# One layer of a hybrid decoder: second group's steps merged, moved between engines and placed anew

### Which function is being tuned?

```python
h = rms_norm(x, norm1_g); proj = h @ w_in
q = rms_norm(sb[:, :, 0], sb_q_norm_g); k = rms_norm(sb[:, :, 1], sb_k_norm_g)
sb_o = rms_norm(stick_breaking_attention(q, k, v), sb_out_norm_g)
...
qkv = jax.nn.silu(causal_depthwise_conv(gdn_qkv, conv_w))          # 4 taps
a_mat = jnp.where(lower_strict, einsum('bhnid,bhnjd->bhnij', k_beta, k) * decay_in, 0.0)
t_inv = lax.linalg.triangular_solve(a_mat + eye, eye, left_side=True, lower=True, unit_diagonal=True)
...
x = x + concat([sb_o, gdn_o]) @ w_out
# PEER, for each token and head
v1, i1 = top_k(q1 @ keys1.T, 16); v2, i2 = top_k(q2 @ keys2.T, 16)
top_score, pos = top_k(v1[:, None] + v2[None, :], 16)
expert_id = i1[pos // 16] * 128 + i2[pos % 16]
x = x + (softmax(top_score) * gelu(u_tab[expert_id] @ h2)) @ v_tab[expert_id]
```

### What does the change do?

- Second group: the norms of q, k and the attention output take both tiles in one step. For q and k the first group does so too.
- Convolution (both groups): ScalarE writes the first tap straight from PSUM; VectorE adds the other three.
- Inverse, tiles 2 and 3, levels 1 to 6: a new VectorE step `blk` multiplies the matrix with a mask of the level (built by GpSimd at the start) into a buffer, ahead of x. The x product takes this masked matrix over all 128 columns of a head and ScalarE copies it out. For y the old half is first put into PSUM by an identity product of 256 columns, the y products add onto it, and ScalarE copies the result.
- Places: each step has a cost on TensorE's side and one on VectorE's; `given` puts a step at the first place where neither engine's backlog is above a share, the smallest share with which the list ends by place 213.
- Choosing rows: the two halves of the index arithmetic are one operation each.

```diff
-    norms = {2: ("sn", 2, 1), 3: ("sn", 3, 1), 4: ("sback", 2, 1), 5: ("sback", 3, 1),
-             6: ("sn", 2, 0), 7: ("sn", 3, 0), 8: ("sback", 2, 0), 9: ("sback", 3, 0)}
+    norms = {3: ("sn", 2, 1), 5: ("sback", 2, 1), 6: ("sback", 3, 1), 7: ("sn", 2, 0), 9: ("sback", 2, 0), 10: ("sback", 3, 0)}
     for u in range(12):
         out.append(("proj", 1, u))
         if u in norms:
             out.append(norms[u])
-    out += stick([2, 3]) + [("osn", 2, 0), ("osn", 3, 0), ("ga", 1, 0)]
+    out += stick([2, 3]) + [("osn", 2, 0), ("ga", 1, 0)]
     for u in range(12, NUNIT):
         out.append(("proj", 1, u))
         if 13 <= u <= 24:
@@ -172,27 +171,49 @@
     mixed = [[("mix", t, 0), ("mix", t, 1), ("wo", t, 0), ("wo", t, 1), ("add", t, 0), ("add", t, 1)] for t in (2, 3)]
     for t in (2, 3):
         steps = inverse(t)
-        out += steps[:2] + [("qk", t, 0), ("mv", t, 0), ("mk", t, 0)] + steps[2:10]
-        out += steps[10:] if t == 2 else spread(steps[10:], mixed[0])
+        levels = [steps[2:4]] + [steps[2 + 2 * lv:4 + 2 * lv] + ([("blk", t, lv + 2)] if lv + 2 < NL else []) for lv in range(1, NL)]
+        out += steps[:2] + [("qk", t, 0), ("mv", t, 0), ("blk", t, 1), ("mk", t, 0), ("blk", t, 2)] + sum(levels[:4], [])
+        out += sum(levels[4:], []) if t == 2 else spread(sum(levels[4:], []), mixed[0])
         out += recur(t)
-    out += mixed[1]
-    cost = {"ht": 0.4, "proj": 1.5, "silu": 0.0, "ga": 0.5, "sqr": 0.0, "ss": 0.7, "x": 0.8, "y": 0.8, "add": 0.8, "sn": 0.9, "sback": 0.6, "o": 0.5, "bc": 1.2,
-            "kk": 0.8, "qk": 0.8, "mk": 0.6, "mv": 0.6, "nw": 0.8, "os": 1.2, "on": 1.2, "mix": 0.6, "wo": 2.0}
-    return [(step, cost.get(step[0], 1.0)) for step in out]
-
-
-SCALE_AT, BEGIN, END = 18, 20, 207
+    return out + mixed[1]
+
+
+
+COST = {"ht": (1.0, 0.0), "proj": (3.7, 0.0), "sn": (0.0, 6.0), "sback": (0.7, 0.0), "z": (1.3, 0.0), "r": (1.5, 0.8),
+        "o": (0.5, 0.0), "osn": (0.0, 6.0), "ga": (1.0, 2.0), "ss": (1.0, 4.0), "bc": (2.0, 1.5), "kk": (1.0, 0.8),
+        "qk": (1.0, 1.5), "mv": (0.7, 0.0), "mk": (0.7, 0.0), "blk": (0.0, 0.8), "x": (1.3, 0.0), "y": (3.0, 0.0),
+        "nw": (1.0, 0.0), "vn": (2.3, 0.0), "os": (2.9, 1.5), "on": (0.0, 5.5), "mix": (0.7, 0.0), "wo": (7.2, 0.0), "add": (0.0, 0.8)}
+SCALE_AT, BEGIN, END = 18, 20, 213
+
+
+def used(n):
+
+    dve = 1.3 + (3.1 if n in PART_AT else 0.0) + (2.8 if n % (UH * TOPK) == 1 else 0.0)
+    return 2.0 if n % NQ == NQ - 1 else 0.0, dve
+
+
+def given(share):
+
+    out, n = [], BEGIN
+    late = list(used(n))
+    for step in second_group():
+        cost = list(COST.get(step[0], (0.0, 0.0)))
+        if step[0] == "proj" and unit(1, step[2])[0] in CHANNELS:
+            cost[1] = 1.9
+        while any(c and l > share for c, l in zip(cost, late)):
+            n += 1
+            late = [max(0.0, l - share) + u for l, u in zip(late, used(n))]
+        late = [l + c for l, c in zip(late, cost)]
+        out.append((n, step))
+    return out
 
 
 def places():
 
     at = {}
-    steps = second_group()
     at.setdefault(SCALE_AT, []).append(("xsc", 1, 0))
-    total, done = sum(c for _, c in steps), 0.0
-    for step, c in steps:
-        at.setdefault(BEGIN + int(done / total * (END - BEGIN)), []).append(step)
-        done += c
+    for n, step in next(g for g in (given(2.0 + 0.02 * k) for k in range(200)) if g[-1][0] <= END):
+        at.setdefault(n, []).append(step)
...
-        squares = [at(150.25, SBW), at(182, SBW)]
-        gsq = [at(152.25, GH, TG), at(178, GH, TG)]
+        squares = [at(150.25, GT, SBW), at(182, GT, SBW)]
+        gsq = [at(154.25, GH, TG), at(178, GH, TG)]
...
-        osb_sq = [at(k, SBW) for k in (8, 12, 184, 184)]
+        osb_sq = [at(8, SBW), at(12, SBW), at(182, GT, SBW)]
...
+        def blocks_at(t, lv):
+
+            return (decT, kbT)[lv % 2][t]
...
+            for lv in range(1, NL):
+                z, n = 1 << lv, P >> lv + 1
+                m = blk_mask[:, P >> lv:2 * P >> lv].rearrange("p (b h) -> p b h", h=2)
+                pool.memset(m, -1.0)
+                pool.drain()
+                pool.memset(m[:, :, 0], 0.0)
+                pool.drain()
+                pool.affine_select(out=m, in_=m, compare_op=ALU.is_ge, fill=0.0, base=0,
+                                   pattern=[[-2 * z, n], [0, 2]], channel_multiplier=1)
+                pool.drain()
+                pool.affine_select(out=m, in_=m, compare_op=ALU.is_ge, fill=0.0, base=z - 1,
+                                   pattern=[[2 * z, n], [0, 2]], channel_multiplier=-1)
...
-                        if i:
+                        if i and t >= GT:
+                            if h == 0:
+                                pe.wait_ge(s["blk_rdy"], blk_count(t, i))
+                            mm = pe.matmul(a[:, cols[h]], blocks_at(t, i)[:, h], TI[t][:, h], start=True, stop=True)
+                        elif i:
                             mm = pe.matmul(a[:, half_cols[h]], AT_[t][:, h], half_of(TI[t][:, h], i, 0), start=True, stop=True)
                         else:
                             mm = pe.matmul(a[:, cols[h]], AT_[t][:, h], ident[:], start=True, stop=True)
@@ -699,17 +748,27 @@
                 elif kind == "y":
                     pe.wait_ge(*read("x", t, i))
                     two = 1 <= i < NL - 1
+
+                    onto = i > 0 and t >= GT
                     if two:
                         a = claim("y", t, i)
+                        if onto:
+                            pe.matmul(a[:, 0:GH * P // 2].rearrange("p (m z) -> p m z", z=1 << i), ident[:], halves_of(TI[t], i, 0),
+                                      start=True, stop=False, skip_group_check=True)
                         for h in range(GH):
-                            mm = pe.matmul(a[:, half_cols[h]], TT[t][:, h], half_of(XW[t][:, h], i, 0), start=True, stop=True)
+                            mm = pe.matmul(a[:, half_cols[h]], TT[t][:, h], half_of(XW[t][:, h], i, 0), start=not onto, stop=True,
+                                           skip_group_check=onto)
                         mm.then_inc(filled("y", t, i)[0], 1)
                     b = claim("y", t, i, int(two))
                     if i:
                         pe.wait_ge(*read("y", t, i - 1, int(i > 1)))
+                    if onto:
+                        pe.matmul(b[:, 0:GH * P // 2].rearrange("p (m z) -> p m z", z=1 << i), ident[:], halves_of(TT[t], i, 1),
+                                  start=True, stop=False, skip_group_check=True)
                     for h in range(GH):
                         if i:
-                            mm = pe.matmul(b[:, half_cols[h]], XW[t][:, h], half_of(TT[t][:, h], i, 1), start=True, stop=True)
+                            mm = pe.matmul(b[:, half_cols[h]], XW[t][:, h], half_of(TT[t][:, h], i, 1), start=not onto, stop=True,
+                                           skip_group_check=onto)
...
-                    ins = act.copy(raw[g][n % 2][:, CONV - 1:], ps)
+
+                    ch = CHANNELS.index(name) * GH + 2 * part + k
+                    if n == 0:
+                        act.wait_ge(s["par_in"], 16 * len(pars))
+                        act.wait_ge(s["consts"], 1)
+                    act.copy(raw[g][n % 2][:, CONV - 1:], ps)
+                    if n >= 2:
+                        act.wait_ge(s["silu_done"], n - 1)
+                    act.activation(conv[g][n % 2][:, 0:CONV - 1], halo[:, ch], ACT.Copy, scale=cwc[:, ch, 0:1])
+                    ins = act.activation(conv[g][n % 2][:, CONV - 1:], ps[:, 0:TG - CONV + 1], ACT.Copy, scale=cwc[:, ch, 0:1])
...
-                    act.activation(squares[g], stage["sk" if i else "sq"][g][:, t % GT], ACT.Square).then_inc(s["sq_rdy"], 1)
+                    act.activation(squares[g], stage["sk" if i else "sq"][g], ACT.Square).then_inc(s["sq_rdy"], 1)
...
+                elif kind == "x" and i and t >= GT:
+                    act.wait_ge(*filled("x", t, i))
+                    act.copy(XW[t], heads(bank_for("x", t, i))).then_inc(read("x", t, i)[0], 1)
+                elif kind == "y" and i and t >= GT:
+                    two = i < NL - 1
+                    for slot, dst in enumerate([halves_of(TI[t], i, 0)] * two + [halves_of(TT[t], i, 1)]):
+                        act.wait_ge(*filled("y", t, i, slot))
+                        act.copy(dst, bank_for("y", t, i, slot)[:, 0:GH * P // 2].rearrange("p (m z) -> p m z", z=1 << i)
+                                 ).then_inc(read("y", t, i, slot)[0], 1)
...
-                if n >= 2:
-                    dve.wait_ge(s["silu_done"], n - 1)
-                dve.drain()
-                dve.tensor_scalar(c, r[:, 0:TG], w[:, 0:1], None, ALU.mult)
+                dve.drain()
                 if g == 0:
                     dve.tensor_copy(halo[:, ch], r[:, TG:TG + CONV - 1])
                 for j in range(1, CONV):
-                    dve.drain()
+                    if j > 1:
```

(84 more changed lines are left out.)

### Where does the old version spend its time?

One profiled execution on the slowest core, in us unless ns is written; L12 is line 12 of the kernel. 1 busy time (PEld: TensorE's weight loads), 2 busy tenths in 40 slices (PEclk: granted clock), 3 DMA queues, 4 the chain that ended last, 5 costly groups with the idle time before them and its releaser, 6 DMA issues.

```text
span 1953.3 us, 18406 instructions
## 1 busy us (share of the span) xinstructions
PE 1339.1 (69%) x5996; PEld 701.0 (36%) x5996; DVE 1118.1 (57%) x2951; ACT 248.3 (13%) x479; POOL 985.5 (50%) x1067
## 2 busy tenths in 40 slices
PE   7999888867777664759558646464496465656667
PEld 6898578533445443545315300000071000000001
DVE  3633477575665775677555565657635666576440
ACT  3323211102231221010101000000010000000000
POOL 3000034355555444455456566666646666666664
PEclk9999899886777786678779776666797667667679
DMA  3224256799888897788899899999979999999998
GB/s 137 81 98 195 100 192 247 276 372 350 323 297 315 338 356 272 259 333 288 312 405 385 319 379 344 358 361 362 379 267 365 352 381 369 356 351 358 382 349 314
DMA packets 160080, 599.53 MB, mean 307 GB/s; under 512 B 19056, under 2 KB 19056, under 8 KB 154352
## 3 DMA queue, kind: packets, MB, share of 16 engines
q0 software_dynamic: 147456, 536.94, 72.9%
q1 hardware_dynamic: 12528, 61.42, 8.2%
HBM read 596.18 MB, written 2.10 MB: 306 GB/s over the span
## 4 chain that ended last, share of the span: by engine, by line
PE 30%; issue 18%; DVE 15%; POOL 15%; DMA 10%; another core or an unknown queue 6%; DVEq 3%; ACT 1%; ACTq 0%; POOLq 0%; SPq 0%
POOL arena L554 8%; POOL arena L543 7%; DMA arena<-in_peer_v,arena 6%; PE psum L848 6%; PE psum L812 6%; DVE arena L1449 5%; PE psum L594 4%; DMA arena<-in_peer_u,arena 4%; PE psum L592 2%; PE psum L796 2%; PE psum L695 1%; PE psum L705 1%; PE psum L712 1%; DVE arena L1139 1%
## 5 line engine op out<-in xcount | busy, mean ns | idle before, releaser
L848 PE MATMUL psum<-arena 128*32 128x512 f32 x2048 | 620.2, 815 | 356.0 <-DMA arena<-in_peer_v,arena 224.4
L1449 DVE CUSTOM_DVE_ANT_0 arena<-arena,psum 128x1024 f32<-128x1024 f32 x512 | 609.6, 1217 | 313.9 <-DMA arena<-in_peer_u,arena 249.2
L554 POOL DMA_INDIRECT arena<-in_peer_v,arena x512 | 483.3, 944 | 489.2 <-PE psum L848 249.2
L543 POOL DMA_INDIRECT arena<-in_peer_u,arena x512 | 485.1, 948 | 462.6 <-PE psum L796 245.4
L848 PEld LDWEIGHTS psum<-arena 128*32 128x32 f32 x2048 | 99.5, 129 | 831.4 <-DMA arena<-in_peer_v,arena 487.1
L812 PE MATMUL psum<-arena 128*128 128x128 f32 x1024 | 127.7, 285 | 31.7 <-issue 30.6
L812 PEld LDWEIGHTS psum<-arena 128*128 128x128 f32 x1024 | 123.1, 200 | 40.5 <-issue 40.5
L594 PE MATMUL psum<-arena 128*128 128x256 f32 x512 | 121.3, 393 | 13.6 <-ACT arena L903 12.4
L594 PEld LDWEIGHTS psum<-arena 128*128 128x128 f32 x512 | 98.7, 197 | 34.2 <-ACT arena L903 12.9
L592 PE MATMUL psum<-arena 128*128 128x256 f32 x384 | 98.4, 416 | 13.6 <-ACT arena L898 10.0
L592 PEld LDWEIGHTS psum<-arena 128*128 128x128 f32 x384 | 79.3, 211 | 31.2 <-ACT arena L898 10.6
(11 more groups left out here) (216 smaller groups left out, 1283.2 us busy)
## 6 DMA issues: line engine op xcount, KB each, us to landing
arena<-in_w_in SPq DMA_DIRECT2D x28, 1024.0 KB, 4.8
arena<-in_peer_w_q SPq DMA_DIRECT2D x16, 1024.0 KB
arena<-in_w_out SPq DMA_DIRECT2D x16, 512.0 KB
arena<-in_peer_u,arena POOLq DMA_INDIRECT x512
arena<-in_peer_v,arena POOLq DMA_INDIRECT x512
arena<-in_x SPq DMA_DIRECT2D x4, 512.0 KB, 4.2
out<-arena SPq DMA_DIRECT2D x16, 128.0 KB
arena<-in_norm_g SPq DMA_DIRECT2D x1, 512.0 KB, 18.2
```

Source lines behind the costliest of these rows:

```text
L543: pool.indirect_dma_start(u_row[n % UB], None, u_d, bass.IndirectOffsetOnAxis(ap=eid[i % 2][:, c:c + 1], axis=0)).then_inc(u_in[n % UB], 16)
L554: pool.indirect_dma_start(v_row[n % VB], None, v_d, bass.IndirectOffsetOnAxis(ap=eidT[k % (2 * PH // UH)][:, at_:at_ + 1], axis=0)).then_i ...
L848: mm = pe.matmul(bank[6 + half][group * UK:(group + 1) * UK], zrows[k % 2][:, z0:z0 + ZW], v_row[n % VB][:, half * 512:(half + 1) * 512], ...
L1449: dve.tensor_tensor_reduce(u_row[n % UB], u_row[n % UB], h2p, 1.0, 0.0, ALU.mult, ALU.add, dots[:, c:c + 1]).then_inc(s["u_free"], 1)
```

### How long did it take before?

| | |
|---|---|
| median of 3 runs | 1952.26 us (1948.29 to 1962.9) |
| the profiled execution | 1955.0 us, span 1953.3 us |
| TensorE matmul busy | 1339.1 us, 69% |
| VectorE busy | 1118.1 us, 57% |
| GpSimd busy | 985.5 us, 50% |
| ScalarE busy | 248.3 us, 13% |
| DMA, bytes moved | 599.53 MB, mean 307 GB/s |
| software DMA queue (the gathers) | 536.94 MB, 72.9% of the 16 DMA engines' span |

### Faster or slower?

New time over old: 1.0157, so slower.

The changed kernel took 1988.5 us (median of 10 runs, 1965.34 to 1995.97) against 1952.25 us of the kernel before (10 runs). The ratio is 1.0157, with a 95% interval of 1.011 to 1.0204: slower, where 1935 us had been forecast. The ratios here leave disturbed executions out, so they are not quite the quotients of the medians.

A forecast was written before the change was run, and what follows sets the result against it. TensorE was taken as the laggard from 380 to 950 us, with GpSimd waiting for its row products. Terms -14 -14 -4 +10 = -22 us, perhaps three quarters reaching the end, -17, gave 1935 us, range 1910 to 1957.

The forecast's parts named there:

- other waits for results [...] depend on the new places: 380 to 950 us: TensorE's waits of 24.2, 5.8 and 13.6 us; a third of their 43.6 us saved, -14 us.
- the three products that it named: TensorE products in 380 to 950 us with idle time of 24.2, 5.8 and 13.6 us before them.
- The start is bound by TensorE and stays: Before the 380 to 950 us stretch: TensorE sets the pace, and the change leaves the time as it was.
- 18 for this stretch alone: 380 to 950 us: VectorE some 18 us lighter, merged norms included, but it isn't the laggard.
- the sum: 380 to 950 us: -14 -14 -4 +10 = -22 us, of which perhaps three quarters reach the end, -17 us.
- The 22 identity products: Second group's inverse, on TensorE: 256 columns each, about 0.42 us apiece, so +9 us.
- The wider x products: Second group's inverse, on TensorE: x at 128 columns instead of 64 costs about +1 us.
- ScalarE would answer faster by 14 us: TensorE's 22.6 us idle before L695, L705 and L712 shrinks, since little-used ScalarE answers faster: -14 us.
- The way to slower that was named: Second group: full identity products, waits moved from VectorE to ScalarE, later end pressing next tile's choice: about 1970 us; slower 0.09.

### Why was the prediction wrong?

**The main cause.** The new places made the kernel slower: each step of the second group set where the backlogs of TensorE and VectorE allow it, and no longer in an even spread over the expert rows. With the changed steps spread evenly again it ran at 0.9939 of the kernel before, and with the new places at 1.0157: the places cost 2.2%, some 43 us. The kernel before with nothing but the new places was slower by 1.0%. The prediction had seen the right stretch, 380 to 950 us, and the right limit, that GpSimd waits for TensorE to free v rows. It then took the new places for a gain: it wrote that "other waits for results [...] depend on the new places" and counted a third of 43.6 us as saved. That was the step that failed. From 380 to 950 us, with as many row products in both kernels, TensorE's idle time before the three products that it named did fall, from 43.6 to 18.5 us; but its idle time before the row products rose from 23.7 to 61.3 us. The prediction took a model that balances the work of two engines for one that shortens waits, and had no term for what the places do to the rows.

**What the places did.** The model puts a step as soon as neither TensorE nor VectorE has too much work behind it. It knows nothing of what a step waits for. An attention step goes TensorE, ScalarE three times, VectorE, TensorE, ScalarE, TensorE. With mostly three dot products between one step's part on VectorE and the next, these hops hide behind row work. The new places crowded the 16 steps in three bunches, the last of them at places 72 to 78, mostly with one or two dot products between them. There they don't hide: VectorE stood 48.4 us before its part of the attention steps (10.6 us in the kernel before, 5.0 with the steps spread evenly), once 12.2 us in one piece. TensorE's row products stood behind the attention steps in its order, so v buffers came free late. GpSimd, which gathers u and v rows in turn, waited 24.2 us for row products between u rows 80 and 96, against 6.2 with even places, and DMA fell to 0.68 of the time between 500 and 560 us, against 0.93 in the kernel before. After the bunch TensorE, with no step at places 79 to 87, ran ahead of VectorE and stood 25.0 us for the weights of its next rows. The 16 rows from 80 on took 66.2 us, and 48.9 with even places. By itself the earlier half of the places, up to the end of the third tile's DeltaNet, cost 1.0% (1.0044 against 0.9939); the attention bunches were not separated from the other steps in it. One hop stays open: of the 12.2 us, 6.3 were spent while ScalarE stood before a copy that no recorded instruction released. The Trainium skill, on its page "TensorE: Matmul & The Clock Gate", section "Architectural detail: the array is 16× 32×32, not 1× 128×128", says of the other engines' queues that "ACT/DVE are strict FIFO"; the trace agrees with it, since VectorE did no dot product in those 12.2 us.

**A second spot.** The fourth tile's steps were also crowded and pushed back, the end of its last level, its recurrence and its output projection into places 203 to 210 and the levels before into 175 to 197. With only this half at the new places the ratio was 1.0112, with only the earlier half 1.0044. The 16 rows from 176 on took 72.0 us in the former and 57.3 in the latter, but this was made up in the next 16 (44.4 against 63.5 us), where fewer steps were left. What stayed was lost in rows 208 to 256, beside the steps pushed to the end: 173.3 us against 148.0, and 183.8 in the changed kernel against 153.8 with even places. Whether the crowding does this, or the end six places later with the next tile's norm and routing behind it, was not separated.

**The first group.** "The start is bound by TensorE and stays" was wrong. The first gather came 11.8 us late. The list of the first group had become shorter by the two norms that were merged, and as the rest is dealt out by its length, two x products now stood directly behind the transposes of k, on the same PSUM bank. TensorE waited 2.32 us for ScalarE each time, and behind each wait came a short stretch at the lower level of the granted clock (0.50), with projections of 4.98 and 5.36 us instead of 3.6. With two empty steps in the list both waits were gone, and the first gather came at 268.8 us instead of 275.0. With even places the empty steps brought it from 270.1 to 266.4 us, and the kernel's time did not change measurably (0.9952 against 0.9939). So some 4 to 6 us of the lateness were the list's; the rest stays open.

**The changed steps.** Their own effect had the right sign: 1.0 - 0.9939 = 0.6%, 12 us, and 0.5% with the first list dealt out as before, where 17 us were forecast. The interval of the first (0.1 to 1.1%) contains the forecast, so that it was smaller is not shown. VectorE got lighter by 32 us over the whole kernel (1118.1 to 1086.0); the forecast was 18 for this stretch alone. Two terms of the sum were off:

- The 22 identity products were put at 0.42 us each, +9 us in all. A product stands in the trace as two records (44 for the 22), so they came to 10.5 + 8.9 = 19.4 us. The wider x products cost less than 1 us, as forecast: with even places 17.6 us in place of 17.0.
- That ScalarE would answer faster by 14 us did not come true. TensorE's idle time before x and y was 22.6 us before, and with even places 12.3 + 9.5 + 1.4 = 23.2 us. What shrank there was the wait before the product of k with itself, from 24.2 to 6.6 us, behind a VectorE that was less busy. That this was the source of the 12 us is a reading of two traces; no run split the steps.

**The way to slower that was named** (identity products in full, waits that only change their author, a later end, 1970 us) was partly right: the identity products and the waits are as it said. But the changed steps are faster with both, so these did not make the kernel slower. The later end may have its share in what was lost after row 208; it was not tried by itself. It had been given 0.09, and slower it was: the bunching that cost the time at the first spot was not among its reasons.

### What carries over to other kernels?

When mixer steps are hung into a stream of row transfers, look at the time that a chain of dependent steps takes across engines, and not at each engine's work alone. Spacing them by that time was not tried here; a plain even spread was 2.2% better here than a balance of work. Try a new model for the places only with the steps held fixed, so that the two effects are timed apart. When waits go from the products that one looks at, look where they went: here to the row products. Removing a step from a list that is dealt out by its length moves all others, so look for pairs that now meet on one PSUM bank.

### What did the runs show of the hardware that was not expected?

In the changed kernel the product before the recurrence is recorded from 992.98 to 994.14 us, and ScalarE, which had nothing else to do, took its result only at 1010.14 us. TensorE's own next product (L795) waited for that. TensorE:

```profile
992.98 1.16 PE L787 MATMUL psum<-arena 128*128 128x128 f32 x8
1010.98 0.77 PE L795 MATMUL psum<-arena 128*128 128x128 f32 x2 [16.84 <-ACT arena L1075]
```

ScalarE:

```profile
984.70 0.37 ACT L1071 COPY arena<-psum 128x256 f32<-128x256 f32 x1 [7.94 <-remote]
1010.14 0.59 ACT L1075 COPY arena<-psum 128x512 f32<-128x512 f32 x1 [25.07 <-remote]
```

The kernel before had the same wait there, 12.20 us, and so had the one with even places, 12.15 us. With the new places for the late half alone it was 5.6 us, and that kernel lost time after row 208 all the same, so this wait is not the cause of the loss; at most the 4.6 us between 12.20 and 16.84 count. "Remote" says that no recorded instruction released ScalarE; what kept it stays open. The Trainium skill, "Perfetto Trace Analysis", section "Tensor Engine Instruction (MATMUL, LD_WEIGHTS)", says that the end of a matmul in the profile is estimated and not observed. The gap of 16 us agrees with that as far as it goes: the recorded end can't be taken here for the moment at which the result was there.
